# Hybrid decoder layer on eight cores: the mLSTM chunk loop reordered, and its causal mask by ScalarE and GpSimd in place of VectorE

### Which function is being tuned?

```python
q = jnp.einsum('bshd,hde->bshe', xch, wq_m[l])      # xch: convolved x, SiLU
k = jnp.einsum('bshd,hde->bshe', xch, wk_m[l])
v = jnp.einsum('bshd,hde->bshe', xmh, wv_m[l])
...
def step(carry, inp):
    C, n, m = carry
    qb, kb, vb, ib, bb = inp
    d = bb[..., :, None] - bb[..., None, :] + ib[..., None, :]
    d = jnp.where(tri, d, -jnp.inf)
    g = bb + m[..., None]
    m_t = jnp.maximum(g, jnp.max(d, axis=-1))
    s_qk = jnp.einsum('bhtk,bhsk->bhts', qb, kb) * jnp.exp(d - m_t[..., None])
    inter = jnp.exp(g - m_t)
    num = (jnp.einsum('bhts,bhsv->bhtv', s_qk, vb)
           + inter[..., None] * jnp.einsum('bhvk,bhtk->bhtv', C, qb))
    den = jnp.sum(s_qk, axis=-1) + inter * jnp.einsum('bhk,bhtk->bht', n, qb)
    h = num / jnp.maximum(jnp.abs(den), jnp.exp(-m_t))[..., None]
    ...
    C_new = decay[..., None, None] * C + jnp.einsum('bhs,bhsv,bhsk->bhvk', wa, vb, kb)
...
h_t = jax.nn.sigmoid(o_m) * h_t
y_m = head_layernorm(h_t, mnorm_g[l])
y_m = (y_m + skip_m[l] * x_cv) * jax.nn.silu(z_m)
```

### Which lines change?

The loop is reordered on all four engines: TensorE makes the next query block ahead of the next scores, and the turn (`back`) goes behind the output gate; VectorE reads the turned tile of two chunks ago at the head of a chunk instead of at the end; GpSimd does the gate product at the head. The mask on VectorE is gone: ScalarE copies the raw scores from PSUM to bf16, and GpSimd multiplies the copy in place by the bf16 mask. PSUM's score bank is then released by ScalarE's copy. The two projection matrices of queries and keys are multiplied together once in the setup (`qk`), so scores take the convolved x itself as keys, `kf` falls away, and the keys of the state are a transpose of x by the identity. In the setup, the gate rows' Exp and Ln stand ahead of the query evictions, and the order of the first projections changes.

```diff
         if i == 5:
-            order += [("mg", 0)]
+            order += [("mg", 0), ("qk", 0)]
         if i in MEM_AT:
             order += [MEM_AT[i]]
-    order += [(n, h) for h in range(4) for n in ("q", "kf")]
-    order += [(n, 4) for n in ("q", "kf")]
-    order += [(n, c) for c in range(2) for n in ("k", "v", "z", "o")]
+    order += [("q", h) for h in range(4)]
+    order += [("q", 4), ("z", 0), ("k", 0), ("v", 0), ("o", 0), ("k", 1), ("v", 1), ("z", 1), ("o", 1)]
     for c in range(NT):
         if c < NT - 5:
-            order += [(n, c + 5) for n in ("q", "kf")]
+            order += [("q", c + 5)]
         if c < NT - 2:
...
                 pool.wait_ge(m_rot, use[("k", c)] + 1)
+                pool.wait_ge(l_s, c + 1)
                 pool.tensor_tensor(out=xcv[:, :, tok(c)], in0=xcv[:, :, tok(c)],
...
                 weight_column(c)
+            def mask(c):
+                pool.wait_ge(l_sc, c + 1)
+                pool.tensor_tensor(out=sqkb[c % 2], in0=sqkb[c % 2], in1=mask_bf[:].unsqueeze(1).to_broadcast([128, 4, 128]),
+                                   op=ALU.mult).then_inc(l_mask, 1)
+
+            mask(0)
             for c in range(NT):
+                if c >= 2:
+                    gate_out(c - 2)
+                if c + 1 < NT:
+                    mask(c + 1)
                 skip_x(c)
...
                     weight_column(c + 2)
-                if c >= 2:
-                    gate_out(c - 2)
                 scale(c)
...
                           skip_group_check=True).then_inc(m_rot, 1)
-                o = take(("kf", 4 * b + h))
-                pe.matmul(o[:], lhsT=wqkv[:, 1, h, :], rhs=xcv[:, h, cols], start=True, stop=True,
-                          skip_group_check=True).then_inc(m_rot, 1)
...
                         src = xcv[:, h, tok(c)] if j == 1 else xmy[:, h, xcol(c * 128, 128)]
-                        m = pe.matmul(o[:, h * 128:(h + 1) * 128], lhsT=src, rhs=wqkv[:, j, h, :], start=True, stop=True,
-                                      skip_group_check=True)
+                        m = pe.matmul(o[:, h * 128:(h + 1) * 128], lhsT=src, rhs=ident_bf[:] if j == 1 else wqkv[:, j, h, :],
+                                      start=True, stop=True, skip_group_check=True)
                     m.then_inc(m_rot, 1)
...
                         ready(("q", c + h))
-                        ready(("kf", c + h))
                 if c >= 1:
-                    pe.wait_ge(l_mask, c)
+                    pe.wait_ge(l_sc, c)
                 if c >= 3:
...
                 for h in range(4):
-                    m = pe.matmul(ps[3][:, h * 128:(h + 1) * 128], lhsT=kTb[(c // 4) % 2][:, h, tin(c)],
+                    m = pe.matmul(ps[3][:, h * 128:(h + 1) * 128], lhsT=xcv[:, h, tok(c)],
                                   rhs=qTb[(c // 4) % 2][:, h, tin(c)], start=True, stop=True, skip_group_check=True)
...
                 pe.wait_ge(l_ln, 4 * c + 4)
-                pe.wait_ge(l_mask, min(c + 3, NT))
+                pe.wait_ge(l_sc, min(c + 3, NT))
                 if c >= 1:
...
                                   stop=True, skip_group_check=True)
+                m.then_inc(m_rot, 1)
+
+                o = take(("qk", 0))
+                for h in range(4):
+                    m = pe.matmul(o[:, h * 128:(h + 1) * 128], lhsT=wT[:, h, :], rhs=wT[:, 4 + h, :], start=h == 0, stop=True,
+                                  skip_group_check=True)
                 m.then_inc(m_rot, 1)
...
             pe.transpose(out=ps[4][:, 128:256], in_=gsp[:, 1, :], identity=ident).then_inc(g_p, 1)
-            for h in range(4):
-                front_block(0, h)
-            pe.wait_ge(n_wo, 128)
+            front_block(0, 0)
+            front_block(0, 1)
             pe.wait_ge(g_v, 4)
...
                       skip_group_check=True).then_inc(g_p, 1)
+            front_block(0, 2)
+            front_block(0, 3)
             pe.wait_ge(g_v, 8)
...
                       skip_group_check=True).then_inc(g_p, 1)
+            front_block(1, 0)
+            pe.wait_ge(n_wo, 128)
+            front_gate(0)
             pe.wait_ge(g_v, 13)
...
             t.then_inc(g_p, 1)
-            front_block(1, 0)
-            for c in range(2):
-                front_kv(c)
-                front_gate(c)
-                front_out(c)
+            front_kv(0)
+            front_out(0)
+            front_kv(1)
+            front_gate(1)
+            front_out(1)
             scores(0)
...
                 update(c)
+                if c < NT - 5:
+                    front_block((c + 5) // 4, (c + 5) % 4)
                 if c + 1 < NT:
                     scores(c + 1)
-                if c < NT - 5:
-                    front_block((c + 5) // 4, (c + 5) % 4)
                 if c < NT - 2:
...
                     front_gate(c + 2)
+                if c < NT - 2:
+                    front_out(c + 2)
                 if c >= 1:
                     back(c - 1)
-                if c < NT - 2:
-                    front_out(c + 2)
             back(NT - 1)
...
                 evac(("q", 4 * b + h), qTb[p][:, h, :])
-                evac(("kf", 4 * b + h), kTb[p][:, h, :])
+
+            def raw_scores(c):
+                act.wait_ge(l_s, c + 1)
+                if c >= 2:
+                    act.wait_ge(l_ab, c - 1)
+                act.copy(out=sqkb[c % 2].rearrange("p h d -> p (h d)"), in_=ps[3][:]).then_inc(l_sc, 1)
...
-            def front_gates(c):
+            def front_gate(c):
                 if c >= 8 and c % 4 == 0:
...
+
+            def front_out(c):
                 if c >= 3:
...
             act.wait_ge(m_xcv, 4 * NB)
-            for h in range(4):
-                front_block(0, h)
...
             act.activation(out=LF, in_=LF, func=AF.Ln, bias=1.0).then_inc(g_a, 1)
+            for h in range(4):
+                front_block(0, h)
+            front_block(1, 0)
             act.wait_ge(g_p, 5)
...
-            front_block(1, 0)
-            for c in range(2):
-                front_keys(c)
-                front_gates(c)
+            front_gate(0)
+            front_keys(0)
+            front_out(0)
+            front_keys(1)
+            front_gate(1)
+            front_out(1)
+            raw_scores(0)
             for c in range(NT):
...
                     front_block((c + 5) // 4, (c + 5) % 4)
+                if c + 1 < NT:
+                    raw_scores(c + 1)
                 if c < NT - 2:
...
                 if c < NT - 2:
-                    front_gates(c + 2)
+                    front_gate(c + 2)
+                    front_out(c + 2)
             norm(NT - 1)
...
                 dve.tensor_copy(out=mg[:].rearrange("p a h g -> p (a h g)"), in_=bank(kind)[:, 0:64]).then_inc(freed(kind), 1)
+                kind = ("qk", 0)
+                dve.wait_ge(m_rot, use[kind] + 1)
+                dve.tensor_copy(out=wqkv[:, 0, :, :].rearrange("p h d -> p (h d)"), in_=bank(kind)[:]).then_inc(freed(kind), 1)
...
-            def mask(c):
-                dve.wait_ge(l_s, c + 1)
-                if c >= 2:
-                    dve.wait_ge(l_ab, c - 1)
-                dve.tensor_tensor(out=sqkb[c % 2][:], in0=ps[3][:].rearrange("p (h d) -> p h d", d=128),
-                                  in1=triu.unsqueeze(1).to_broadcast([128, 4, 128]), op=ALU.mult).then_inc(l_mask, 1)
-
...
                 values(c)
-            mask(0)
             for c in range(NT):
+                if c >= 2:
+                    back(c - 2)
                 outputs(c)
...
                 state(c)
-                if c + 1 < NT:
-                    mask(c + 1)
                 if c < NT - 2:
...
                 moments(c)
-                if c >= 1:
-                    back(c - 1)
             finish_stats(NT - 1)
+            back(NT - 2)
             back(NT - 1)
```

More of the change, by code:

```diff
@@ L144, in mlstm_stage @@
     l_ln, l_xs, l_y = sem("l_ln"), sem("l_xs"), sem("l_y")
-    l_yt, l_bk = sem("l_yt"), sem("l_bk")
+    l_yt, l_bk, l_sc = sem("l_yt"), sem("l_bk"), sem("l_sc")
     order = []
@@ L510, in gates @@
                         ready(("mg", 0))
+                        ready(("qk", 0))
                     else:
```

### What does the profiler show before the change?

One profiled execution on the slowest core, in us unless ns is written; L12 is line 12 of the kernel. 1 busy time (PEld: TensorE's weight loads), 2 busy tenths in 40 slices (PEclk: granted clock), 3 DMA queues, 4 the chain that ended last, 5 costly groups with the idle time before them and its releaser, 6 DMA issues. The chain is left out here.

```text
span 1590.3 us, 34597 instructions; the slowest of 8 cores (1577.0 to 1590.3 us)
## 1 busy us (share of the span) xinstructions
PE 1379.7 (87%) x11364; PEld 775.4 (49%) x11364; DVE 856.1 (54%) x2283; ACT 948.8 (60%) x1555; POOL 252.9 (16%) x335
## 2 busy tenths in 40 slices
PE   3777588887599999899998999989996999859998
PEld 2444355444355565555665555655563444424443
DVE  2988388889645422543226433263323777715554
ACT  4776466656326777666775767757694666612222
POOL 6652044455400001000010000010001000000000
PEclk9888799999799999999999999989998999969999
DMA  9860000033000003000030000030003110045553
GB/s 194 225 164 23 1 2 1 2 27 29 1 1 1 2 2 28 2 2 1 2 28 2 2 1 2 2 28 2 2 1 60 15 14 1 1 122 209 199 205 146
DMA packets 47995, 69.65 MB, mean 44 GB/s; under 512 B 30288, under 2 KB 31440, under 8 KB 47824
## 3 DMA queue, kind: packets, MB, share of 16 engines
q1 hardware_dynamic: 14544, 52.34, 10.0%
q0 software_dynamic: 33280, 15.10, 8.5%
HBM read 65.75 MB, written 16.78 MB: 52 GB/s over the span
## 5 line engine op out<-in xcount | busy, mean ns | idle before, releaser
L1092 ACT ACTIVATE pt<-psw 128x1024 bf16<-128x1024 f32 (+1 forms) x576 | 509.8, 963 | 181.8 <-PE psw L1030 178.3
L1047 PE MATMUL psw<-V,pt 128*128 128x129 bf16 x4224 | 345.3, 223 | 11.7 <-DVE osb L1145 6.0
L1047 PEld LDWEIGHTS psw<-V,pt 128*128 128x128 bf16 x4224 | 243.4, 98 | 136.6 <-issue 131.6
L1030 PE MATMUL psw<-qd,shared 64*128 64x512 bf16 (+3 forms) x1152 | 215.5, 368 | 7.2 <-ACT pt L1092 3.7
L1008 PE MATMUL psw<-hT,shared 128*128 128x512 bf16 x768 | 184.8, 385 | 10.6 <-POOL V L981 6.5
L984 POOL TENSOR_TENSOR dsm<-dsm,dmhalf 128x4 f32<-128x4 f32 x32 | 32.3, 1009 | 732.8 <-DVE dsm L1172 732.8
L364 PE MATMUL psw<-hT,wm_bf 128*128 128x512 bf16 x512 | 131.6, 403 | 11.0 <-DMA wm_bf<-w_in 3.7
L1263 PE MATMUL psw<-hT,shared 128*128 128x512 bf16 x512 | 123.1, 385 | 2.1 <-PEq L925 1.3
L1008 PEld LDWEIGHTS psw<-hT,shared 128*128 128x128 bf16 x768 | 71.6, 99 | 85.5 <-issue 18.4
L1030 PEld LDWEIGHTS psw<-qd,shared 64*128 64x128 bf16 x1152 | 59.6, 92 | 99.4 <-issue 53.4
L1458 ACT ACTIVATE junk<-hT 128x1024 bf16<-128x1024 f32 x32 | 33.8, 1057 | 114.6 <-DVE hT L1473 114.6
(11 more groups left out here) (201 smaller groups left out, 2027.3 us busy)
## 6 DMA issues: line engine op xcount, KB each, us to landing
hT<-x SPq DMA_DIRECT2D x32, 512.0 KB, 4.2
out<-hT SPq DMA_DIRECT2D x32, 512.0 KB, 3.0
shared<-w_in POOLq DMA_DIRECT2D x24, 256.0 KB, 7.1
kT<-x SPq DMA_DIRECT2D x9, 512.0 KB, 6.2
zs<-x SPq DMA_DIRECT2D x8, 512.0 KB, 6.4
scr<-x SPq DMA_DIRECT2D x8, 512.0 KB, 6.1
vc<-x SPq DMA_DIRECT2D x7, 512.0 KB, 7.6
shared<-w_out POOLq DMA_DIRECT2D x12, 256.0 KB, 11.9
```

Of the source, the lines that this page charges most:

```text
L1030: x = pe.matmul(pair(s)[:, m, f:512], lhsT=keys(h, kb * 128, 128)[r, :], rhs=qdb[(8 * h + g) % NQ][r, f:512], start=True, stop=True, skip_ ...
L1047: x = pe.matmul(ps[4 + a // 3][:, (a % 3) * 129:(a % 3 + 1) * 129], lhsT=ptb[s % NP][:, m, t * 128:(t + 1) * 128], rhs=V1b[h % 2][:, kb, : ...
L1092: act.activation(out=ptb[s % NP][:, :, f:512], in_=pair(s)[:, :, f:512], func=AF.Exp).then_inc(d_exp, 1)
```

### How fast was the old version?

| | before |
|---|---|
| median of three runs (lowest to highest) | 1593.35 us (1591.51 to 1598.41) |
| the profiled execution: its time, and span of its slowest core | 1591.81 us, 1590.3 us |
| spans of the eight cores | 1577.0 to 1590.3 us |
| TensorE busy over the span | 1379.7 us (87%) |
| VectorE busy | 856.1 us (54%) |
| ScalarE busy | 948.8 us (60%) |
| GpSimd busy | 252.9 us (16%) |

### What happened to the run time?

Run time went down by 0.94%.

The changed kernel took 1578.49 us (median; 1576.16 to 1578.99), 0.9906 of the time before, with a 95% interval of 0.9887 to 0.9925: about 15 us less, where 36 were forecast, and outside the range of 1542 to 1574.

A forecast was written before the change was run, and what follows sets the result against it. VectorE was taken to set the chunk loop's pace, held up by a ring through its mask and TensorE's turn. From 1593 us, 32 x (7.27 - 6.2) = 34 us and 2 us of setup came off: 1557 us, range 1542 to 1574.

The forecast's parts named there:

- 32 equal chunks: Chunk loop: every chunk falls from 7.27 to about 6.2 us, 32 x (7.27 - 6.2) = 34 us.
- chunk before: Chunk loop of the old kernel: one chunk takes 7.27 us, measured between two denominator starts; VectorE works about 6.28 of it.
- chunk after: Chunk loop: VectorE keeps 5.6 us without the mask; 0.3 to 0.6 us clash and some turn latency make about 6.2 us.
- GpSimd has room: Chunk loop: GpSimd, busy 49 of 100 us, can take the mask product of about 1.04 us.
- The clash with GpSimd: Statistics and decay on VectorE: waits for GpSimd's products add 0.3 to 0.6 us a chunk.
- The strongest way to slower: Chunk loop: VectorE's SBUF-only operations each wait for a whole GpSimd product; 7.6 us a chunk, about 1604 us; slower 0.04.
- The old ring: Chunk loop: VectorE's mask releases TensorE's turn, ahead of output gate, next attend and denominator; VectorE idles about 1 us a chunk.
- The 2 us allowed for a shorter setup: Setup: earlier gate rows and five dropped key evictions may give 2 us more, an allowance.

### Why was the prediction right on the side and wrong on the size?

**The main cause.** The gain is the loop's, 14.6 us (225.5 to 210.9), and eight of its 32 chunks gave none. In those chunks GpSimd also issues a weight load for the next stage (0.97 us) behind its power for the norm. With the issue alone moved ahead of the power, into GpSimd's wait for VectorE's moments, these chunks fell from 8.28 to 6.30 us and the kernel took 1559.10 us, 0.9775 of the time before, in place of 1578.49 and 0.9906. By the chunks' own times the price is 8 x (8.28 - 6.27) = 16.1 us; the two medians differ by 19.4, and what exceeds the chunks' price lies outside the loop.

**How the ring closes.** The statistics product is a 128x4 product on VectorE that takes 0.15 us when nothing holds it and needs GpSimd's power of the chunk before. In a chunk with a load it ends at 326.26 us and the next one at 331.35 + 3.21 = 334.56, 8.30 us later. Between them lie VectorE's state, values and moments (to 329.61), GpSimd's two operations for the power (to 331.24), the issue (to 332.18), the gate product and the mask (to 334.47). In a chunk without a load the ring is shorter by the issue and by the mask: its end is the gate product (309.50), and the statistics product ends at 309.52. With GpSimd's mask product cut from 128x512 to 128x4 elements, chunks without a load stayed at 6.27 us and those with one fell to 7.33.

**The failed step: 32 equal chunks.** The prediction's sum was 32 x (7.27 - 6.2) = 34 us, a chunk before less a chunk after. The chunk after was sized well: 6.24 us on average over the first 19 intervals. But one chunk without a load stood for all, and the loads were put at nothing, without a reason. They stood in GpSimd's stream, and they already cost before: 8.08 us against 7.07. After the change a load cost 2.0 us over its neighbours instead of 1.0, as the mask now stood in the ring behind it. Of the 19 us that are missing (34 less the 15.3 of the profiled core) the eight chunks account for 10: 8.6 were forecast there, and 1.7 were lost. The other mis-sized term is the chunk before: 7.07 us on average, not 7.27.

**"GpSimd has room" was the wrong reading.** The prediction gave GpSimd the mask product because it was 49% busy before, so that 1.04 us more seemed to fit; in chunks without a load it did. The measure that counted was the order of its work after the moments, not its share.

**The clash with GpSimd was right in kind, and too small.** The prediction let VectorE's operations on SBUF wait for GpSimd's products, and added 0.3 to 0.6 us a chunk for it. The statistics product took 1.04 us in nearly all chunks without a load, a hold of 0.89: it starts 0.14 us after GpSimd's gate product (302.22 and 302.08), both follow the same moments, and both end together. The Trainium skill, "SBUF — State Buffer", section "SBUF: two separate sides", says that of a VectorE instruction with two SBUF inputs and a GpSimd instruction that reads SBUF the one that starts first gets the shared port pair for the whole instruction, and that the other fully blocks; the trace agrees here, 302.22 + 1.04 = 303.26 against the gate product's end at 303.23. No run moved the gate product alone by enough to test this hold by itself. That the chunk still came to 6.2 us is in part luck: the chunk before from which the sum started already held such waits (0.37 us for the same product in the chunk measured, 0.15 in the next). The strongest way to slower, a VectorE operation held for whole GpSimd products and 7.6 us a chunk, did come, to 8.28 us, but in eight chunks only.

**The old ring was there, but hardly in the chunks without a load.** The prediction took VectorE for the engine that sets the pace, held up by a ring: its mask releases TensorE's turn, the transpose of the normalised tile (19.8 us of waits in 200). Split by stretches, the waits of the turn in the kernel before were these in 18 chunks without a load, 200.3 to 328.5 us (who waited for whom, us in total, times, longest):

```profile
PE psw L447 <- ACT hs L672: 4.3, 13, 0.4
PE psw L447 <- DVE scr L806: 2.7, 5, 0.6
```

and this in the eight with a load, 328.7 to 393.2 us:

```profile
PE psw L447 <- DVE scr L806: 9.7, 8, 2.0
```

The last four chunks had 7.8 us more for the mask. So in most chunks without a load, on which the sum was built, the turn waited for ScalarE's normalisation and not for the mask; and TensorE was as busy as VectorE (87.76 and 86.34 us between 200 and 300 us), so that VectorE alone set the pace there is not shown.

**Which part made the gain.** With the mask left on VectorE, the new order and the folded projection together took the loop from 225.5 to 216.1 us and the kernel to 1578.47 us, 0.9897. Which of the two did it is not shown: the dropped eviction (0.59 us) stood ahead of the normalisation in ScalarE's stream, so the fold may have its share. The mask's move took the loop on to 210.9 us. On the profiled cores it gained 127.0 - 118.6 = 8.4 us in the first 19 intervals and 1.4 in the last four, and lost about 4 us in the eight with a load (62.2 to 66.3). The kernel's time did not show the rest (1578.47 and 1578.49 us). With the loads ahead in both, the mask's move was worth 12.9 us of the loop and 10.7 us of the time (1569.76 to 1559.10; ratios 0.9856 and 0.9775).

**The setup.** The 2 us allowed for a shorter setup did not show: the loop began at 193.5 us before and 194.3 after, with a spread of about 7 us among the cores.

### What carries over to other kernels?

Take the price of a loop from all its iterations: list the intervals first, and price the ones that carry extra work on their own. An engine with a low busy share can still set the pace, when its work stands between one engine's result and the same engine's next start; what is added to it then belongs in a wait that it has anyway. Before moving a product from VectorE to GpSimd, look which of VectorE's operations with two SBUF operands will start just behind a GpSimd product.

### What did the runs show of the hardware that was not expected?

The hold is not always for one instruction. In a chunk with a load the statistics product started at 323.06 us, 0.13 us into GpSimd's issue and 0.86 us before the gate product, and was still held until the mask after it had ended (3.20 us). By the Trainium skill's rule ("SBUF — State Buffer", "SBUF: two separate sides") it should have passed as the first to start, or at the latest between the gate product and the mask; the trace differs, and the measurement decides. The recorded starts on GpSimd are rough, so which of the two asked first is not shown. With the copy of the weight column (0.2 us) put between the issue and the gate product it did pass, in 0.16 us, and the decay then took 2.83 us. What decides who comes next between two GpSimd operations is left open.

The differential stage, which no kernel here touches, took 739.6 us before from its first to its last exponential, 741.8 after, and 736.8 and 736.6 in the two runs with the new order and the mask on VectorE (medians of the eight cores, one profiled execution each). In the other kernels with the mask on GpSimd it took 739.5 to 742.0 us. The 5.0 us between 741.8 and 736.8 are about as long as the 5.2 us by which the loop of the changed kernel is shorter than that of the kernel with the mask left on VectorE, so the two times came out alike. What sets this stage's time was not tried.
